# Weight stream of a two-layer encoder trunk: from transfers of one chunk to transfers of two

**Profiler page.** The page is one execution under the profiler, slowest core; times in us unless marked ns, Lnnn a source line. Parts: engine busy times, 40 slices in busy tenths (PEclk is TensorE's granted clock), DMA queues, the critical chain, the costliest instruction groups (busy, mean ns, idle before and its releaser), DMA issues.

```text
span 696.5 us, 7861 instructions
## 1 busy us (share of the span) xinstructions
PE 577.0 (83%) x3308; PEld 322.2 (46%) x3308; DVE 207.3 (30%) x330; ACT 180.5 (26%) x288; POOL 7.5 (1%) x18
## 2 busy tenths in 40 slices
PE   7999997997678777767699999979976787777776
PEld 6888885541314323131278876855423142231311
DVE  4777334221111121101365545342211111211011
ACT  5646225210101011010464856252101010110100
POOL 0100000000000000000000000000000000000000
PEclk9999899999978898998889999999989789989977
DMA  9979520799999999999999433207999999999994
GB/s 357 420 317 355 196 72 15 316 422 421 422 420 421 422 420 420 422 421 421 421 418 413 156 121 119 102 1 303 422 422 421 422 422 421 421 422 419 421 421 196
DMA packets 33406, 236.12 MB, mean 339 GB/s; under 512 B 3728, under 2 KB 3728, under 8 KB 5200
## 3 DMA queue, kind: packets, MB, share of 16 engines
q1 hardware_dynamic: 32352, 231.00, 80.9%
q0 software_dynamic: 1008, 4.49, 1.8%
HBM read 234.43 MB, written 1.05 MB: 338 GB/s over the span
## 4 chain that ended last, share of the span: by engine, by line
DMA 54%; PE 36%; DVE 3%; ACT 2%; issue 2%; SPq 1%; DVEq 0%; ACTq 0%
DMA raw<-stream 53%; PE psum L173 6%; PE psum L174 6%; PE psum L175 6%; PE psum L1123 6%; PE psum L1095 3%; DMA h<-x 1%; PE psum L1171 1%; PE psum L951 1%; PE psum L475 1%; PE psum L246 1%; SPq L153 1%; PE psum L688 1%; ACT whi L163 1%; PE psum L702 1%
## 5 line engine op out<-in xcount | busy, mean ns | idle before, releaser
L1123 PE MATMUL psum<-raw,x 128*32 128x512 f32 x1024 | 146.2, 679 | 74.3 <-DMA raw<-stream 74.1
L1123 PEld LDWEIGHTS psum<-raw,x 128*32 128x32 f32 x1024 | 26.5, 114 | 177.2 <-DMA raw<-stream 106.7
L1216 DVE TENSOR_TENSOR h<-psum,h 128x512 f32<-128x512 f32 x64 | 44.3, 692 | 166.4 <-PE psum L1171 166.4
L1123 PE MATMUL psum<-raw,hidT 128*32 128x512 f32 x512 | 64.0, 629 | 18.5 <-DMA raw<-stream 10.3
L1095 PEld LDWEIGHTS psum<-pick,hn 128*128 128x128 f32 x512 | 69.7, 222 | 18.6 <-issue 16.7
L1196 ACT ACTIVATE gate<-psum 128x256 f32<-128x256 f32 x16 | 6.1, 383 | 269.5 <-PE psum L1123 269.5
L1095 PE MATMUL psum<-pick,hn 128*128 128x128 f32 x512 | 72.7, 309 | 1.7 <-DVE pick L1072 1.7
L168 DVE TENSOR_TENSOR wlo<-raw,whi 128x2048 fp32r<-128x2048 f32 x26 | 60.2, 2318 | 33.8 <-ACT whi L163 33.7
L1171 PE MATMUL psum<-y,pickT 128*128 128x512 f32 x128 | 66.4, 666 | 0.0
L173 PE MATMUL psum<-whi,hnT_hi 128*128 128x512 f32 x144 | 58.0, 403 | 0.6 <-DVE hnT_lo L267 0.6
L174 PE MATMUL psum<-whi,hnT_lo 128*128 128x512 f32 x144 | 56.9, 395 | 0.0
(11 more groups left out here) (204 smaller groups left out, 490.0 us busy)
## 6 DMA issues: line engine op xcount, KB each, us to landing
raw<-stream SPq DMA_DIRECT2D x218, 1024.0 KB, 26.3
h<-x SPq DMA_DIRECT2D x1, 1024.0 KB, 7.5
pb<-even_bias POOLq DMA_DIRECT2D x1, 1024.0 KB, 14.0
pool_c<-even_pool POOLq DMA_DIRECT2D x1, 1024.0 KB, 5.1
gain<-gains POOLq DMA_DIRECT2D x2, 512.0 KB, 6.7
out<-h SPq DMA_DIRECT2D x2, 512.0 KB, 3.9
pb<-even_bias POOLq DMA_DIRECT2D x1, 512.0 KB, 8.8
cst<-consts SPq DMA_DIRECT2D x1, 290.5 KB, 5.4
```

The source lines that it names most:

```text
L1123: nc.tensor.matmul(psum[rows, b, :], lhs[:, rows], raw[:, c % RAW, e * W4:(e + 1) * W4], start=start, stop=stop).then_inc(moe_used, 1)
L1216: nc.vector.tensor_tensor(h[:, t, cols], bank(b), h[:, t, cols], ALU.add).then_inc(m.h_added, 1)
```

**Old kernel.**

| what | value |
|---|---|
| median of three runs | 695.38 us |
| profiled execution: its own time | 698.28 us |
| profiled execution: span of the profile | 696.5 us |
| TensorE busy | 577.0 us (83%) |
| VectorE busy | 207.3 us (30%) |
| ScalarE busy | 180.5 us (26%) |
| moved by the transfers | 236.12 MB, mean 339 GB/s |
| chain that ended last: share of transfers | 54% |
| chain that ended last: share of TensorE | 36% |

**Computes.**

```python
for layer in range(2):
    hn = rms_norm(h, mix_norm[layer])
    proj = hn @ w_in[layer]                       # 1024 -> 2048 (even), 2560 (odd)
    mixed = concat(branch_a(proj), branch_b(proj))  # even: band attention | pooling
                                                    # odd: gating unit | stick-breaking attention
    h = h + mixed @ w_out[layer]
    xn = rms_norm(h, ffn_norm[layer])
    # top-1 group of 4, then top-2 of the 8 experts in it, per position
    combine = route(xn, w_rg[layer], w_re[layer])   # positions x 32
    for e in range(32):
        hid = silu(xn @ w_gate[layer, e]) * (xn @ w_up[layer, e])   # 1024 -> 256
        out += (combine[:, e] * hid) @ w_down[layer, e]             # 256 -> 1024
    h = h + out
```

**Modification.** Two neighbouring chunks become one transfer of 2 MB, with 16 KB together for each partition in the source. The 12 places become six of two chunks, with a semaphore each; a place is filled again when the second of its two chunks has been used, and a chunk counts as landed when its pair has landed. The constants and x are issued ahead of the first pair. The skipped path takes its columns from the new layout.

```diff
+PAIR_SLOTS = RAW // 2
-        raw_landed = [sem(f"raw_landed{i}") for i in range(RAW)]
+        pair_landed = [sem(f"pair_landed{i}") for i in range(PAIR_SLOTS)]
-        def load_chunk(sp, c):
-
-            before_it = c - RAW
+        def load_pair(sp, n):
+
+
+            before_it = 2 * n + 1 - RAW
             if before_it >= 0:
                 if is_moe(before_it):
                     sp.wait_ge(moe_used, EACH * (moe_no(before_it) + 1))
                 else:
                     sp.wait_ge(lo_done, mixer_no(before_it) + 1)
-            sp.dma_start(raw[:, c % RAW, :], stream[c]).then_inc(raw_landed[c % RAW], 16)
+            at_slot = 2 * n % RAW
+            sp.dma_start(raw[:, at_slot:at_slot + 2, :].rearrange("p a n -> p (a n)"), stream[n]
+                         ).then_inc(pair_landed[n % PAIR_SLOTS], 16)
 
         def chunk_landed(eng, c):
-            eng.wait_ge(raw_landed[c % RAW], 16 * (c // RAW + 1))
+            n = c // 2
+            eng.wait_ge(pair_landed[n % PAIR_SLOTS], 16 * (n // PAIR_SLOTS + 1))
...
         def _(sp):
-            load_chunk(sp, 0)
             sp.dma_start(cst[:], consts).then_inc(cst_landed, 16)
             sp.dma_start(h[:], x_in.rearrange("a (t p) d -> p (a t) d", p=P)).then_inc(x_landed, 16)
-            for c in range(1, MOE0 + MOE_CHUNKS - 3 + RAW):
-                if c == RAW + 3:
+            load_pair(sp, 0)
+            behind = (MOE0 + MOE_CHUNKS) // 2 - 2 + PAIR_SLOTS
+            for n in range(1, behind):
+                if n == PAIR_SLOTS + 2:
                     sp.wait_ge(ev.pool_c_landed, 16)
-                load_chunk(sp, c)
+                load_pair(sp, n)
 
             spill_sp(sp, 0)
-            for c in range(MOE0 + MOE_CHUNKS - 3 + RAW, CHUNKS):
-                load_chunk(sp, c)
+            for n in range(behind, CHUNKS // 2):
+                load_pair(sp, n)
...
+    stream = stream.reshape(CHUNKS // 2, 2, P, CH).transpose(0, 2, 1, 3).reshape(CHUNKS // 2, P, 2 * CH)
```

More of the change, by code:

```diff
@@ L1254, in spill_sp @@
                         sp.wait_ge(spl.y_done, 4 * n)
[L1255 to L1260, removed]
+                    c = (MOE_C0[layer] + PER_QUAD * (n // EACH)) // 2
+                    for b in range(2):
+                        cols = slice(b * CH + (n % EACH) * W4, b * CH + (n % EACH + 1) * W4)
+                        sp.dma_start(spill_gu[:, b::2, :], stream[c:c + GU_CHUNKS // 2, :, cols
+                                                                  ].rearrange("a p n -> p a n")).then_inc(spl.landed, 16)
+                        sp.dma_start(spill_down[:, b::2, :], stream[c + GU_CHUNKS // 2:c + PER_QUAD // 2, :, cols
+                                                                    ].rearrange("a p n -> p a n")).then_inc(spl.landed, 16)
                 sp.wait_ge(spl.h_added, 4 * ALL)
@@ L1278, in spill_pe @@
                 for n in range(ALL):
-                    pe.wait_ge(spl.landed, 32 * (n + 1))
+                    pe.wait_ge(spl.landed, 64 * (n + 1))
                     if n:
```

**Effect.** Change in run time: +0.6%.

Seven runs of the changed kernel took 699.54 to 703.12 us, median 700.46; seven of the kernel before, in the same comparison, 694.76 to 698.26 us, median 697.02. The ratio is 1.006 with a 95% interval of 1.0038 to 1.0081: slower by 0.6%, some 4 us (the means of the seven runs differ by 4.2 us, the medians by 3.4). The profiled execution took 701.6 us with a span of 699.9 us, 3.4 us more than the span before.

What follows compares the result with a forecast made beforehand. Transfers were taken to set the time in the two expert stages, a chain through ScalarE and VectorE in the first 20 us. Costs 2.8 + 1.8 + 1.8 = 6.4 us gave 701.8; less 1.4 us gain, 700.4 us, range 694.0 to 703.5.

Steps and rivals of the forecast that it cites:

- The late start: At the kernel's start, the first projection, at 14.8 us before, starts 2.8 us later, behind the 3.4 MB and chunk 0's cast.
- The restart of the stream: In each layer's expert stage, the stream starts again after two used chunks instead of one: 0.88 us, twice.
- Two chunks behind the last landing: At each layer's end, the last pair leaves two chunks to multiply after it lands: again 0.88 us, twice.
- The gain in rate: In the expert stages, half as many transfers and descriptors: 8.7 us back if 421 becomes 430 GB/s, 1.4 us likeliest.
- the odd mixer: In the mixers, no transfer waits to gain from; no time was given for them.

**Why the prediction was right.**

The forecast was 700.4 us, slower by over 0.5% as the likeliest case; measured were 700.46 us and a ratio of 1.006, whose interval of 1.0038 to 1.0081 reaches below 0.5%. The main cause is the start: the first weights come as 2 MB behind x, the first projection begins 3.2 us later (17.86 us instead of 14.66) and then at half the clock, and the step behind the first four chunks of projection, the turning of q, begins at 41.67 us instead of 36.59. With the first chunk sent alone ahead of x, and all chunks from the third on in pairs, the ratio was 0.9998 (0.9973 to 1.0023): the loss was gone. The path was right; that the total came so close is in part luck, since several terms were mis-sized and their errors cancelled.

- **The late start, forecast 2.8 us.** The path was as forecast: the pair lands near 12 us, ScalarE and VectorE take chunk 0 ahead of the turned x, the first projection was forecast at 17.6 us and came at 17.86. With both engines told to take x first it came at 16.38, in one trace. But the term was 5.1 us by the time q was turned. The prediction had noted that TensorE would idle some 5 us (it was 6.83) and gave that no price. The granted clock fell to 0.50 from 17 to 20 us, and with 36 warm-up products in place of eight, which kept TensorE busy, 2.0 us came back. The Trainium skill, "TensorE: Matmul & The Clock Gate", section "What's actually happening", says that the array runs at one of two clocks, 1.2 or 2.4 GHz, by how busy it has been lately; the windows here agree, 0.50 after the idling and 1.00 without it.
- **The restart of the stream, forecast 0.88 us in each layer.** The stream starts again when two chunks have been used instead of one. From the first product of the stage to the first refill it took 1.99 us instead of 1.13, 0.86 us more, in both layers.
- **Two chunks behind the last landing, forecast 0.88 us in each layer.** The last pair of a layer leaves two chunks to multiply instead of one. In the second layer 1.92 us instead of 1.06, as forecast; in the first 3.16 us instead of 1.07, a larger cost: the clock there was 0.72 in this execution (340 to 346 us), where the kernel before had 1.00 (334 to 339 us).
- **The gain in rate, forecast 1.4 us in all.** This is the other term that was far off. The rate rose from 421 to 428 GB/s, and from the first refill to the last landing the stages took 211.21 and 209.84 us instead of 213.04 and 212.52: 4.5 us. The two rates alone would give 6.8 us on the 84 chunks per layer behind the restart; where the rest went is not shown. The prediction could not tell a cost per row from the rate of the bytes, and put it low. With the old rows of 8 KB, but still 2 MB per transfer, the rate was 421 GB/s again, so it depends on the rows, not on the number of transfers. The Trainium skill, "DMA: Bandwidth & Descriptors", section "Why small descriptors are slow (HBM only)", gives a fixed overhead of about 3 cycles for a packet, with 32 bytes moved in a cycle, and holds combining worthwhile only at 256 bytes or less; an estimate from it is 259 cycles for a row of 8 KB and 515 for one of 16 KB, a gain of 0.6%. The measured 1.7% is larger, and the measurement decides.
- **Nothing was forecast for the odd mixer.** There the changed kernel won back 1.5 us of its lag (6.2 us at the end of the first expert stage, 4.7 at the start of the second). The kernel before ran the first products of that mixer at a clock of 0.55 (350 to 355 us), the changed one at 0.99 (356 to 360 us). The traces of the other kernels tell against the pairs as the cause. This stretch took 133.46 us before and 131.97 in the changed kernel; with transfers of one chunk and x ahead of chunk 0 it took 131.97 as well, and with pairs but the parts of x made first, or the pair issued first, 134.26 and 134.35. In all eight traces it was short (130.1 to 132.3 us) where the last expert products ahead of it took longer than at full clock, and long (133.5 to 134.4 us) where they ran at full clock. So the 1.5 us won here and the extra 1.2 us behind the first layer's last landing go together, and neither is shown to come from the pairs.

The sum of what the two traces show at the end of the last expert products is 5.1 + 1.7 + 2.9 - 4.5 - 1.5 = 3.7 us, near the 3.4 us between the two medians; the forecast was 5.0 us. It had set the costs too low by 2.3 us at the start and 1.2 us at the last landings, and the gains too low by 3.1 us in the rate and 1.5 us in the odd mixer, and these nearly cancel. Without the first layer's extra 1.2 us and the odd mixer's 1.5 us, which the other traces don't tie to the pairs, the sum is 4.0 us. The rest of the agreement in the time itself is chance: the kernel before took 697.02 us in this comparison, 1.6 us more than the 695.38 us that the forecast started from.

**What to carry to other kernels.**

Load the first operand of a kernel in a piece no larger than its first step needs, and make transfers large only behind it: here one first chunk of 1 MB, sent alone ahead of x, undid the whole loss (smaller pieces were not tried). A transfer moved forward helps only if the engine that reads it comes to it earlier in its own order of instructions, so read that order before the order of the transfers. Price a wait of TensorE together with the clock at which the products behind it run.

**What the runs showed that was not expected.**

The rate of the weight stream depends on the length of the rows even at 8 KB: 421 GB/s with rows of 8 KB in transfers of 1 MB or 2 MB, 428 GB/s with rows of 16 KB, with the transfer engines shown as fully busy in all three. A full busy share is thus no proof that the bytes move as fast as they can.

Identical parts of the program ran at different clocks in different traces. From the second group of attention products (line 475 before, 480 in the changed kernel) to line 492 or 497, where the even mixer's attention is turned, the kernel before, the changed one and the one with 36 warm-up products took 12.5 us (75.51 to 88.02 us before, 80.60 to 93.07 us in the changed kernel), with a granted clock of 0.51 in five of them (80 to 85 us before, 85 to 90 us in the changed kernel). In the five other kernels the same steps took 9.3 us at a clock of 1.00. No edit touches these steps, and transfers of one chunk and of two stand on both sides. Each kernel left one trace, so what decides it is not shown. Such a stretch of 3.2 us is as large as the effect under study, so two profiles are compared step by step and not by their spans.
